# GpSimd's activation split moved between the two weight splits of each feed-forward tile

## The chip, the cores and the metric

The kernel runs on one core of a Trainium2 chip. The metric is device time in microseconds of one execution; the median of three runs of the kernel before is 1272.58 us (1271.19 to 1276.5).

## The reference

One layer of a streaming encoder on a sequence of 1024 positions with 1024 features. It has two sub-layers, and the change touches only the second, the gated feed-forward with a causal depthwise convolution of width 3:

```python
a, gate = split(h @ w_up, 2)          # 1024 -> 2 x 2816
a = conv3(a) + conv_b                 # along the sequence, per feature
x = x + g2 * ((gelu(a) * gate) @ w_down)
```

Everything is float32. The kernel multiplies in a reduced form of it (fp32r), with each operand split into a high part and the rest: hi*hi + hi*lo + lo*hi, three matmuls for one product.

## The kernel before

The sequence is taken in two halves of 512 positions (`h` = 0 and 1, 128x512 activations). The 2816 inner features are 22 tiles of 128, in three groups of 8, 8 and 6 tiles (`GROUPS`, L35). So there are 44 feed-forward tiles in all. For each tile TensorE runs two **weight units**: first the unit of the activated branch, into PSUM bank `u`, then the unit of the gate branch, into bank 4 + `u`. An up unit is 24 matmuls of 128x512 (8 tiles of the contraction, three matmuls each; `gemm`, L1904, its matmuls L1916, L1917 and L1919). After the tiles of a group come 8 down units, which multiply the group's activations with `w_down`: 24 matmuls each in the groups of 8 tiles and 18 in the group of 6. The first of them waits tile by tile for `act_lo_ready`.

Weights pass through a ring of two slots, unit n in slot n % 2. SyncE loads `w_raw` (`loads`, L526, it waits for the low part two units back), ScalarE copies it to the high part `w_hi` (`hi_in`/`split_hi`, L748, it waits until the unit two before has left the slot), GpSimd subtracts to give the rest, `w_lo` (`w_lo_unit`, L573 to L575), and TensorE begins a unit when `w_lo_ready` has counted it. So the low part of the next unit is made while the unit before it runs.

The activations of tile f take this way: ScalarE copies the first bank for the convolution and applies tap and bias (`conv_input`, L1151), VectorE adds two taps (L1780, L1784), ScalarE does GELU (L1168), VectorE multiplies with the gate branch (L1792, `act_f`, two buffers), ScalarE copies the product to `act_hi` (`act_split`, L1173), GpSimd subtracts to give `act_lo` (L732; L721 in the third group of the first half). Orders are written out by hand. ScalarE's for a tile is: `w_hi` of the next tile's first unit, `conv_input`, GELU, `w_hi` of the next tile's second (gate) unit, `act_hi`. GpSimd's is: `w_lo` of the next tile's first unit, `w_lo` of its gate unit, `act_lo` of this tile.

What lies beside this differs by stretch. In the first half VectorE also runs a search for key thresholds (`search_for`, L1449), 2.2 us of it by the kernel's own estimate between the second tap and the product, and more behind the product. In the third group of the first half, attention of late blocks runs beside the units: TensorE, ScalarE and VectorE have work of it between the steps, and GpSimd adds masks to biases (`late_masked_bias`, L679). In the second half there is nothing beside the feed-forward. At the start of each half the first tile is different: its two units run together while the normalised tiles are still being made (`first_up`, L2211), and the low parts of the next tile's two units are made meanwhile.

Of the kernel before, what the change touches and what calls it, by code (L numbers as in the profile page):

```python
# [20 lines left out]
ALU = mybir.AluOpType  # L21
# [56 lines left out]
def build(nc, a, out):  # L78
    with ExitStack() as ctx:
        def at(name, shape, offset):  # L80
            return nc.alloc_sbuf_tensor_at(name, shape, F32, offset=BASE + offset)

        def sem(name):
            return ctx.enter_context(nc.semaphore(name))
# [16 lines left out]
        act_hi = at("act_hi", [P, 8, HALF], RA)  # L101
        act_lo = at("act_lo", [P, 8, HALF], RA + 16384)
# [8 lines left out]
        act_f = at("act_f", [P, 2, HALF], RA + 57856)  # L111
# [119 lines left out]
        def r(ap):  # L231
            return ap.bitcast(F32R)
# [12 lines left out]
        def backwards(ap):  # L245

            *dims, (step, n) = ap.ap
            return bass.AP(tensor=ap.tensor, offset=ap.offset + step * (n - 1), ap=[*dims, [-step, n]])
# [114 lines left out]
        act_hi_ready = sem("act_hi_ready")  # L363
        act_lo_ready = sem("act_lo_ready")
# [17 lines left out]
        def half_base(h):  # L382
            return N_IN + N_HALF * h

        def group_bases(h):
            n, f, res = half_base(h) + N_OUT, 0, []
            for g, nf in enumerate(GROUPS):
                res.append((g, nf, n, n + 2 * nf, f))
                n += 2 * nf + KD
                f += nf  # L390
            return res
# [62 lines left out]
        def _(sp):  # L454
# [74 lines left out]
            def bias_slice(I):  # L529
# [4 lines left out]
                             ).then_inc(bias_slice_loaded[I % 2], 16)  # L534

            (_, _, nu1, _, _), (_, nf2, nu2, nd2, _) = group_bases(0)[1:]
            loads(N_IN + 2, nu1 - N_IN, 0)
            sp.wait_ge(y_turned, KD)
# [33 lines left out]
        def _(pool):  # L572
            def w_lo_unit(slot, ready, i=None):  # L573
                pool.wait_ge(w_hi_ready, ready)
                pool.tensor_tensor(r(w_lo[:, slot]), w_raw[:, slot], w_hi[:, slot],  # L575
                                   ALU.subtract).then_inc(w_lo_ready, 1)

            def lo(n):
                hi_t, lo_t = w_of(n)
                raw = w_raw[:, n % 2]  # L580
                pool.wait_ge(w_hi_ready, n + 1)
                if n == U_KIWI:
                    raw, hi_t, lo_t = raw[:, :, 64:], hi_t[:, :, 64:], hi_t[:, :, 64:]
                pool.tensor_tensor(r(lo_t), raw, hi_t, ALU.subtract).then_inc(w_lo_ready, 1)  # L584
# [77 lines left out]
            def tables_ready(h):  # L662
                pool.wait_ge(bias_masked, h + 1)
                pool.wait_ge(masks_ready, h + 1)

            def masked_bias(I):
                b, hd = I // HEADS, I % HEADS
                if I >= 10:
                    pool.wait_ge(dsa_biased, I - 1)
                pool.tensor_tensor(bias_e[:, I % 2, 0:P * (b + 1)], backwards(bias_0[:, hd, 0:P * (b + 1)]),  # L670
                                   score[:, SC[b]:SC[b] + P * (b + 1)], ALU.add).then_inc(bias_and_mask, 1)

            def late_masked_bias(I):
                b = I // HEADS
                if I % (2 * HEADS) == 0:
                    pool.wait_ge(masks_ready, b // 2)
                pool.wait_ge(bias_slice_loaded[I % 2], 16 * ((I - FIRST_LATE) // 2 + 1))
                t = bias_m[:, I % 2, 0:P * (b + 1)]
                pool.tensor_tensor(t, t, backwards(score[:, SC[b]:SC[b] + P * (b + 1)]), ALU.add).then_inc(bias_and_mask, 1)  # L679
# [10 lines left out]
            for h in range(2):  # L690
                nb = half_base(h)

                def pairs(base, count):
                    with pool.Fori(0, count, 1) as i:
                        for j in (2, 3):
                            w_lo_unit((base + j) % 2, base + j + 1 + 2 * i)


                if h == 0:
                    lo(N_IN + 1)  # L700
                    tables_ready(0)
                    pool.wait_ge(pool_done, 2)
                    pool.wait_ge(ada_rest_summed, 32)
                    for I in range(HEADS * 2, FIRST_LATE):
                        masked_bias(I)
                pairs(nb, N_OUT // 2 - 1)
                for j in range(2):
                    n = nb + N_OUT + j
                    pool.wait_ge(w_hi_ready, n + 1)
                    pool.tensor_tensor(r(up_lo[j][:]), w_raw[:, n % 2], up_hi[:, j], ALU.subtract).then_inc(w_lo_ready, 1)  # L710
                for g, nf, nu, nd, f0 in group_bases(h):
                    F = 2 + NF * h + f0
                    if (h, g) == (0, 2):
                        late_masked_bias(FIRST_LATE)
                        for f in range(nf):
                            for j in range(2):
                                late_masked_bias(FIRST_LATE + 2 * f + j + 1)
                                n = nu + 2 * f + j + 2
                                w_lo_unit(n % 2, n + 1)
                            pool.wait_ge(act_hi_ready, F + f + 1)  # L720
                            pool.tensor_tensor(r(act_lo[:, f]), act_f[:, f % 2], act_hi[:, f], ALU.subtract).then_inc(act_lo_ready, 1)  # L721
                        for k in range(KD):
                            if 2 * nf + k + 1 < FIRST_LATE:
                                late_masked_bias(FIRST_LATE + 2 * nf + k + 1)
                            w_lo_unit((nd + k + 2) % 2, nd + k + 3)
                        continue
                    with pool.Fori(0, nf // 2, 1) as i:
                        for u in range(2):
                            for j in (2, 3):
                                w_lo_unit((nu + j) % 2, nu + j + 1 + 2 * u + 4 * i)  # L730
                            pool.wait_ge(act_hi_ready, F + 1 + u + 2 * i)
                            pool.tensor_tensor(r(act_lo[:, u + 2 * i]), act_f[:, u], act_hi[:, u + 2 * i],  # L732
                                               ALU.subtract).then_inc(act_lo_ready, 1)
                    pairs(nd, KD // 2)
            pool.wait_ge(rms_kept, 2)
            for g in range(BY_POOL):
# [1640 lines left out]
```

## Time and profile before

| | before |
|---|---|
| median of three runs | 1272.58 us |
| the profiled execution's own time | 1272.06 us |
| its span, first to last instruction | 1270.0 us |
| PE busy (matmul) | 1214.0 us, 96% |
| VectorE, ScalarE, GpSimd busy | 707.0, 579.5, 622.6 us |
| mean granted TensorE clock | 0.982 |

The profile is of one execution; times are microseconds from the span's start. PE is TensorE's matmuls, PEld its weight loads (they run ahead of the matmuls), DVE VectorE, ACT ScalarE, POOL GpSimd, SP SyncE. The end of a matmul is modelled and matmuls overlap, so starts are compared rather than ends. A wait's "releaser" is what the engine waited for last.

### The profile page before, as it was taken

The numbers are of one execution on the slowest core, as the hardware profiler recorded it, in microseconds if no ns is written. First come the engines' busy times: TensorE is split into PE (matmuls) and PEld (weight loads), VectorE is DVE, ScalarE is ACT, GpSimd is POOL, SyncE is SP. The second block draws the span as 40 slices with busy tenths as digits, with TensorE's granted clock in tenths as the row PEclk, the third lists the DMA queues.
The fourth block names the chain that finished last, engine by engine and source line by source line (L and its number), as shares of the span: only waits on it lengthen the run. The fifth ranks groups of instructions, "written<-read, shape, count | busy, mean of one in ns | idle before, by whom it ended". The sixth has DMA issues, their size and how long they took to land.

```text
span 1270.0 us, 17299 instructions
## 1 busy us (share of the span) xinstructions
PE 1214.0 (96%) x5814; PEld 1005.2 (79%) x5814; DVE 707.0 (56%) x1406; ACT 579.5 (46%) x997; POOL 622.6 (49%) x315
## 2 busy tenths in 40 slices
PE   6898999987899999999999999999999999999997
PEld 5687788866788888888878887888888888888876
DVE  5944877987866898989983433353522111111223
ACT  5245666655843444234423665552544134422443
POOL 0045755874314355445545666334355445544555
PEclk8899999998999999999999999999999999999999
DMA  8657663550123122232224443324222222322223
GB/s 309 201 182 253 183 197 104 167 149 25 43 87 113 50 100 100 99 109 90 99 99 141 133 141 131 135 75 151 74 100 99 93 92 97 99 99 99 92 98 141
DMA packets 58664, 153.92 MB, mean 121 GB/s; under 512 B 6600, under 2 KB 20296, under 8 KB 58608
## 3 DMA queue, kind: packets, MB, share of 16 engines
q1 hardware_dynamic: 47760, 135.64, 31.2%
q10 hardware_dynamic: 10848, 17.57, 4.3%
q8 instruction: 31, 0.51, 0.2%
q14 instruction: 25, 0.20, 0.0%
HBM read 142.66 MB, written 10.52 MB: 121 GB/s over the span
## 4 chain that ended last, share of the span: by engine, by line
PE 42%; issue 24%; POOL 15%; DVE 11%; ACT 3%; DMA 3%; SPq 1%; ACTq 0%; POOLq 0%; DVEq 0%
PE ps L1916 10%; PE ps L1917 10%; PE ps L1919 10%; POOL w_lo L575 10%; DVE unread L1378 4%; POOL act_lo L732 3%; PE ps L2207 2%; DMA w_ada<-in_w_ada 1%; PE ps L1895 1%; PE ps L1896 1%; PE ps L1940 1%; PE ps L2196 1%; PE ps L2186 1%; PE ps L1900 1%; PE ps L1842 1%
## 5 line engine op out<-in xcount | busy, mean ns | idle before, releaser
L575 POOL TENSOR_TENSOR w_lo<-w_raw,w_hi 128x1024 fp32r<-128x1024 f32 x148 | 354.8, 2398 | 436.0 <-ACT w_hi L748 436.0
L1916 PE MATMUL ps<-h_hi,w_hi 128*128 128x512 f32 x896 | 354.9, 396 | 2.9 <-POOL w_lo L584 2.9
L1917 PE MATMUL ps<-h_lo,w_hi 128*128 128x512 f32 x896 | 350.2, 391 | 0.0
L1919 PE MATMUL ps<-h_hi,w_lo 128*128 128x512 f32 x896 | 331.4, 390 | 0.0
L748 ACT ACTIVATE w_hi<-w_raw 128x1024 fp32r<-128x1024 f32 x148 | 156.8, 1059 | 335.9 <-PE ps L1919 328.1
L1916 PEld LDWEIGHTS ps<-h_hi,w_hi 128*128 128x128 f32 x896 | 168.9, 188 | 38.1 <-POOL w_lo L584 3.7
L1919 PEld LDWEIGHTS ps<-h_hi,w_lo 128*128 128x128 f32 x896 | 168.4, 188 | 36.1
L1917 PEld LDWEIGHTS ps<-h_lo,w_hi 128*128 128x128 f32 x896 | 169.0, 189 | 32.4
L1780 DVE SCALAR_TENSOR_TENSOR ps<-conv_in,conv_w,ps 128x512 f32<-128x512 f32 x44 | 33.2, 754 | 207.2 <-ACT ps L1161 207.2
L1916 PE MATMUL ps<-act_hi,w_hi 128*128 128x512 f32 x352 | 140.2, 398 | 5.0 <-POOL act_lo L732 2.6
L1919 PE MATMUL ps<-act_hi,w_lo 128*128 128x512 f32 x352 | 137.6, 391 | 0.0
L1917 PE MATMUL ps<-act_lo,w_hi 128*128 128x512 f32 x352 | 137.4, 390 | 0.0
L1728 DVE SCALAR_TENSOR_TENSOR x<-ps,mod,x 128x512 f32<-128x512 f32 (+1 forms) x64 | 48.0, 751 | 159.6 <-PE ps L1919 159.4
L1378 DVE TENSOR_SCALAR_CACHE_REDUCE unread<-score,trial 128x640 uint8<-128x640 f32 (+1 forms) x124 | 130.6, 1077 | 2.2
L615 POOL TENSOR_TENSOR w_ada<-w_ada,cond 128x1024 f32<-128x1024 f32 x32 | 76.7, 2408 | 45.4 <-DMA w_ada<-in_w_ada 45.3
L1916 PEld LDWEIGHTS ps<-act_hi,w_hi 128*128 128x128 f32 x352 | 66.3, 188 | 20.3 <-POOL act_lo L732 5.1
L1919 PEld LDWEIGHTS ps<-act_hi,w_lo 128*128 128x128 f32 x352 | 66.2, 188 | 14.0
L1917 PEld LDWEIGHTS ps<-act_lo,w_hi 128*128 128x128 f32 x352 | 66.3, 188 | 12.6
L1361 DVE SCALAR_TENSOR_TENSOR score<-ps,wis,score 128x512 f32<-128x512 f32 (+3 forms) x70 | 46.0, 657 | 30.8 <-ACT ps L808 27.1
L732 POOL TENSOR_TENSOR act_lo<-act_f,act_hi 128x512 f32 x38 | 49.7, 1307 | 25.9 <-ACT act_hi L1173 25.7
L1168 ACT ACTIVATE conv_t<-ps 128x512 f32<-128x512 f32 x44 | 26.3, 598 | 70.6 <-DVE ps L1784 70.6
L808 ACT ACTIVATE ps<-ps 128x512 f32<-128x512 f32 (+3 forms) x80 | 38.9, 502 | 35.1 <-PE ps L1940 34.9
(262 smaller groups left out, 1856.5 us busy)
## 6 DMA issues: line engine op xcount, KB each, us to landing
w_raw<-in_w SPq DMA_DIRECT2D x173, 512.0 KB, 3.2
w_ada<-in_w_ada SPq DMA_DIRECT2D x48, 512.0 KB, 4.3
x_sb<-in_x SPq DMA_DIRECT2D x4, 1024.0 KB, 9.8
q_st<-qk_dram SPq DMA_DIRECT2D x32, 128.0 KB, 4.1
out<-fin_o ACTq DMA_DIRECT2D x14, 256.0 KB, 2.1
qi_st<-qi_dram ACTq DMA_DIRECT2D x18, 128.0 KB, 4.7
qk_dram<-qk_hi ACTq DMA_DIRECT2D x4, 512.0 KB, 2.7
qk_dram<-qk_lo ACTq DMA_DIRECT2D x4, 512.0 KB, 3.7
```

Source lines behind the costliest of these rows:

```text
L575: pool.tensor_tensor(r(w_lo[:, slot]), w_raw[:, slot], w_hi[:, slot], ALU.subtract).then_inc(w_lo_ready, 1)
L615: pool.tensor_tensor(t, t, cond[:], ALU.mult).then_inc(ada_weighted, 1)
L732: pool.tensor_tensor(r(act_lo[:, u + 2 * i]), act_f[:, u], act_hi[:, u + 2 * i], ALU.subtract).then_inc(act_lo_ready, 1)
L748: act.activation(r(w_hi[:, slot]), w_raw[:, slot], ACT.Copy).then_inc(w_hi_ready, 1)
L808: act.activation(ps[:, 4 + i % 4, 0:n], ps[:, 4 + i % 4, 0:n], ACT.Relu, scale=IDX_DIM ** -0.5).then_inc(relu_ready, 1)
L1361: dve.scalar_tensor_tensor(out=dst, in0=ps[:, 4 + i % 4, 0:n], scalar=wgt, in1=dst, op0=ALU.mult, op1=ALU.add).then_inc(scores_added, 1)
L1378: dve.tensor_scalar(unread[:, b % 2, 0:P * (b + 1)], sc_of(b), limit, None, op, ALU.add, accum_out=found[:, b - HB:b - HB + 1]).then_inc(k ...
L1728: dve.scalar_tensor_tensor(out=o, in0=ps[:, bank], scalar=gate, in1=o, op0=ALU.mult, op1=ALU.add).then_inc(residual_added, 1)
L1780: dve.scalar_tensor_tensor(out=ps[:, u], in0=conv_in[:, u, 1:HALF + 1], scalar=conv_w[:, w_row, 1:2], in1=ps[:, u], op0=ALU.mult, op1=ALU. ...
L1916: pe.matmul(ps[:, bank], r(hi_t[:, kk]), r(xh(kk)), start=(i == 0), stop=False)
L1917: pe.matmul(ps[:, bank], r(hi_t[:, kk]), r(xl(kk)), start=False, stop=False)
L1919: mm = pe.matmul(ps[:, bank], r(lo_t[:, kk]), r(xh(kk)), start=False, stop=last_k)
```

## The change

GpSimd's subtraction for `act_lo` of a tile is issued before the `w_lo` subtraction of the next tile's gate unit, not behind it, in the third group of the first half (written out) and in the loop of all other groups. No other engine's program changes, and GpSimd does the same instructions.

```diff
@@ third group of the first half
                             for j in range(2):
                                 late_masked_bias(FIRST_LATE + 2 * f + j + 1)
+                                if j == 1:
+                                    pool.wait_ge(act_hi_ready, F + f + 1)
+                                    pool.tensor_tensor(r(act_lo[:, f]), act_f[:, f % 2], act_hi[:, f],
+                                                       ALU.subtract).then_inc(act_lo_ready, 1)
                                 n = nu + 2 * f + j + 2
                                 w_lo_unit(n % 2, n + 1)
-                            pool.wait_ge(act_hi_ready, F + f + 1)
-                            pool.tensor_tensor(r(act_lo[:, f]), act_f[:, f % 2], act_hi[:, f], ALU.subtract).then_inc(act_lo_ready, 1)
@@ all other groups
                     with pool.Fori(0, nf // 2, 1) as i:
                         for u in range(2):
-                            for j in (2, 3):
-                                w_lo_unit((nu + j) % 2, nu + j + 1 + 2 * u + 4 * i)
+                            w_lo_unit(nu % 2, nu + 3 + 2 * u + 4 * i)
                             pool.wait_ge(act_hi_ready, F + 1 + u + 2 * i)
                             pool.tensor_tensor(r(act_lo[:, u + 2 * i]), act_f[:, u], act_hi[:, u + 2 * i],
                                                ALU.subtract).then_inc(act_lo_ready, 1)
+                            w_lo_unit((nu + 1) % 2, nu + 4 + 2 * u + 4 * i)
```

## Rows read from the trace of the kernel before

**Rows 1.** Waits of PEld: engine line waited for, total us, times, longest us

```profile
PEld ps L1916 <- POOL act_lo L732: 5.1, 5, 1.9
...
PEld ps L1916 <- POOL w_lo L575: 0.5, 1, 0.5
```

**Rows 2.** Timeline, one second-half tile: start, duration, engine, line, operation [idle before]

```profile
1070.98 0.61 ACT L1173 ACTIVATE act_hi<-act_f 128x512 f32 x1
...
1071.15 2.39 POOL L575 TENSOR_TENSOR w_lo<-w_raw,w_hi 128x1024 fp32r<-128x1024 f32 x1 [3.04 <-ACT w_hi L748]
1073.51 1.30 POOL L732 TENSOR_TENSOR act_lo<-act_f,act_hi 128x512 f32 x1
...
1075.04 0.19 PEld L1916 LDWEIGHTS ps<-h_hi,w_hi 128*128 128x128 f32 x1
```

**Rows 3.** Timeline, first tile of the first half

```profile
434.99 0.63 ACT L1173 ACTIVATE act_hi<-act_f 128x512 fp32r<-128x512 f32 x1 [2.54 <-DVE act_f L1792]
...
435.83 1.29 POOL L732 TENSOR_TENSOR act_lo<-act_f,act_hi 128x512 f32 x1 [12.69 <-ACT act_hi L1173]
437.07 2.40 POOL L575 TENSOR_TENSOR w_lo<-w_raw,w_hi 128x1024 fp32r<-128x1024 f32 x1
...
434.03 0.19 PEld L1919 LDWEIGHTS ps<-h_hi,w_lo 128*128 128x128 f32 x1
434.26 0.19 PEld L1916 LDWEIGHTS ps<-h_hi,w_hi 128*128 128x128 f32 x1
```

**Rows 4.** Timeline, the one weight load that waited for a low part in this loop

```profile
443.10 2.41 POOL L575 TENSOR_TENSOR w_lo<-w_raw,w_hi 128x1024 fp32r<-128x1024 f32 x1 [3.62 <-ACT w_hi L748]
...
445.55 0.19 PEld L1916 LDWEIGHTS ps<-h_hi,w_hi 128*128 128x128 f32 x1 [0.46 <-POOL w_lo L575]
445.66 0.19 PEld L1917 LDWEIGHTS ps<-h_lo,w_hi 128*128 128x128 f32 x1
```

**Rows 5.** Timeline, first tile of the second half

```profile
910.85 0.63 ACT L1173 ACTIVATE act_hi<-act_f 128x512 fp32r<-128x512 f32 x1 [0.96 <-DVE act_f L1792]
...
911.40 0.19 PEld L1916 LDWEIGHTS ps<-h_hi,w_hi 128*128 128x128 f32 x1
```

**Rows 6.** Windows: PEclk is the third number from the end

```profile
41.50:48.00 6.50, 6.45 (x16) 5.08 (x17) 6.32 (x11) 1.15 (x1) 0.31 (x1) 0.55 0.81 224
784.00:789.00 5.00, 4.83 (x18) 4.23 (x19) 1.44 (x2) 2.91 (x6) 4.79 (x3) 0.66 0.53 204
...
1227.00:1229.00 2.00, 1.43 (x6) 1.21 (x7) 0.27 (x1) 0.43 (x1) 0.52 (x1) 1.00 0.71 250
```

**Rows 7.** Timeline, the weight loads at those three places, each with its wait

```profile
41.55 0.29 PEld L1895 LDWEIGHTS ps<-h_hi,w_first 128*128 128x128 f32 x1 [4.06 <-DVE h_lo L1279]
...
784.17 0.19 PEld L1916 LDWEIGHTS ps<-act_hi,w_hi 128*128 128x128 f32 x1 [2.29 <-POOL act_lo L721]
...
1227.57 0.19 PEld L1916 LDWEIGHTS ps<-act_hi,w_hi 128*128 128x128 f32 x1 [1.86 <-POOL act_lo L732]
```

**Rows 8.** Timeline, a tile beside the search: first group, then second group, first half

```profile
475.33 0.63 ACT L1173 ACTIVATE act_hi<-act_f 128x512 f32 x1 [1.19 <-DVE act_f L1792]
...
478.09 0.19 PEld L1916 LDWEIGHTS ps<-h_hi,w_hi 128*128 128x128 f32 x1
...
563.18 0.63 ACT L1173 ACTIVATE act_hi<-act_f 128x512 f32 x1 [1.59 <-DVE act_f L1792]
...
565.55 0.19 PEld L1916 LDWEIGHTS ps<-h_hi,w_hi 128*128 128x128 f32 x1
```

**Rows 9.** Timeline, third tile of the third group, first half

```profile
729.76 0.61 ACT L1173 ACTIVATE act_hi<-act_f 128x512 fp32r<-128x512 f32 x1
...
733.45 0.19 PEld L1916 LDWEIGHTS ps<-h_hi,w_hi 128*128 128x128 f32 x1
```

**Rows 10.** The loop's weight loads by SyncE (L526): from issue to landing

```profile
DMA to landing us min/median/max: 3.0/3.2/5.1
```

**Rows 11.** All `act_lo` subtractions of L732: durations in ns, min/median/max

```profile
L732 POOL TENSOR_TENSOR act_lo<-act_f,act_hi x38: 1260/1296/1805, 435.8 to 1226.3; 128x512 f32 x38
```

## The prediction

> **What bounds the kernel now.** I looked first at the table of engine times: matmuls are in flight 96% of the span, so what matters is whether TensorE is made to wait. The waits of its weight loads come next [rows 1], since a unit starts with a weight load. In the whole run they waited once, 0.5 us, for a low part from the loop in question, and six times for `act_lo`, each time in the first down unit of a group: five times for 5.1 us together, and once, in the third group of the first half, 2.29 [rows 7], 7.4 in all. So the weight splits are almost free today, and the little that GpSimd costs sits at six group ends. Last comes the timeline of one plain tile [rows 2]: how long before TensorE needs it is the gate unit's low part there? GpSimd begins it at 1071.15 and the load that needs it comes at 1075.04; it has ended at 1073.54, 1.5 us early. `act_lo`, 1.30 us, follows and nobody waits for it inside a group. That 1.5 us is the cover the change spends: in front of the low part it puts `act_lo` and, more, the wait for `act_hi`, which hangs on VectorE's product.
>
> **The new chain.** From the start of `act_hi` on ScalarE to the gate unit's first weight load there are three steps. One tile of before shows the first two in the new order, because there `act_lo` happened to be followed at once by a low part [rows 3]: `act_hi` starts at 434.99, `act_lo` at 435.83, the low part at 437.07 and lasts 2.40. A weight load that waits starts 0.04 after the low part's end (443.10 + 2.41, then 445.55) [rows 4]. Sum: 0.84 + 1.24 + 2.40 + 0.04 = 4.52 us after `act_hi` starts. Of a late start TensorE recovers 0.11: the next weight load came 0.11 behind the late one instead of the usual 0.23 [rows 3, 4]. So stall = (`act_hi` start + 4.52) - (due load) - 0.11, where the due load is the row of before.
>
> **Second half, plain tiles.** `act_hi` 1070.98 + 4.50 (its copy is 0.02 shorter there) = 1075.48, due 1075.04 [rows 2]: 0.44 late, stall 0.35. Product, copies and due time all follow the end of the gate unit there, so every tile pays the same. Twenty tiles: 7.0. The last tile of the third group is worse: its down unit has 18 matmuls, so the next unit is due 6 matmuls of 0.23, 1.4, earlier: 0.35 + 1.4 = 1.7. Together 8.7.
>
> **First tile of each half.** The next gate unit's low part was ready long before; now it waits for the first tile's whole activation chain. First half: 434.99 + 4.52 - 434.26 - 0.11 = 5.1 [rows 3]. Second: 910.85 + 4.52 - 911.40 - 0.11 = 3.9 [rows 5]. Together 9.0. After a wait of 4.06 us the granted clock averaged 0.55 for 6.5 us (at the lower level, 1.2 GHz, most of it), which loses 0.45 x 6.5 = 2.9; after 2.29 us it was 0.66 for 5 us, 1.7 lost; after 1.86 us it stayed at 1.00 [rows 6, 7]. The two stalls lie nearest the first of these: 2 x 2.9 = 5.8, with 1.7 each as the lower end and nothing excluded below the row of 2.29.
>
> **First half, beside the search.** There `act_hi` is late, for VectorE does search work between the taps and the product. First group: 475.33 + 4.52 - 478.09 - 0.11 = 1.65; second group: 563.18 + 4.52 - 565.55 - 0.11 = 2.04 [rows 8]. It isn't paid in every tile, though. The late chain starts from the end of the tile's first unit, and a stall s moves the gate unit and everything due after it by s, but not that chain. So the next tile's stall is 1.65 - s, with the plain 0.35 as floor: stalls go in pairs. First group, seven tiles after the first: 0.35, 1.30, 0.35, 1.30, 0.35, 1.30, 0.35 = 5.3. Second group, eight: 2.04, 0.35, 1.69, 0.35, 1.69, 0.35, 1.69, 0.35 = 8.5. The first of them means an idle load of 2.2 us, nearest the row of 2.29 [rows 7]: 1.7 for the clock. Together 15.5.
>
> **Third group, first half.** Here the units are longer but ScalarE is behind as well. The third tile gives 729.76 + 4.50 - 733.45 = 0.81 late [rows 9], 0.7 stall; there are five such tiles, and I take 0.65 for the mean, 3.2. The down unit still waits some 0.5 for its last `act_lo`, and 0.1 for the next low part: 3.8 together. The mask additions that stand between keep their places relative to the first low part; SyncE's queue (weights, then a bias slice) waits for a low part that is 2 us later, with longer units to cover it, so I cost it at nothing; without that cover a weight load takes 3.2 us to land [rows 10].
>
> **What it removes.** `act_lo` comes before the down unit needs it: five of the six waits go and most of the sixth (the rest is counted above), 7.4 less 6 x 0.15 that a load of a running stream idles or recovers, 6.5; the 0.3 behind the old 0.46 wait [rows 4] is overlaid; and the 1.7 of clock behind the 2.29 wait goes. Together -8.5.
>
> **Nothing else.** The ring's load for a slot starts when its low part is done. That is later, but it then has a whole unit, 24 x 0.23 = 5.5 us, before ScalarE may copy it, and needs 3.2 [rows 10]; if it took the longest seen, 5.1, a few would just be late. VectorE's wait for `act_lo` two tiles back only eases.
>
> The moved subtraction now runs closer to VectorE's work, so does it slow down? Its 38 rows have a median of 1.296 us and one at 1.805 [rows 11], so I take no change. The Trainium skill (GPSIMD Engine Reference, Specifications) says that GpSimd shares its SBUF interfaces with VectorE and that they contend when VectorE runs an instruction in a two-port mode or with two SBUF inputs. By that rule each of the 22 first-half subtractions could cost the 0.5 of the slow row, in pairs half of it, and the sum would be 22 x 0.25, some 5 us, more; of the rows only one in 38 agrees.
>
> **Sum.** 8.7 + 9.0 + 5.8 + 15.5 + 3.8 - 8.5 = 34.3. The profiled execution took 1272.06, 0.5 below the median shown; 1272.06 + 34.3 = 1306.4, rounded **1306 us**, slower by 2.7%. About 0.5% (6.4 us) is what a measurement of this kernel can tell from no change.
>
> **The rivals.**
> *The clock falls behind the middle stalls too.* Seven stalls lie between 1.3 and 1.7, and the clock held after 1.86 but not after 2.29 [rows 6, 7]; here such stalls recur every other tile. Seven times 1.7 is 11.9: 1318 us. Against it speaks the 1.86 row, which is one case. The Trainium skill (TensorE: Matmul & The Clock Gate, HAM oscillation) describes a kernel that paid the slow clock again at every wait between blocks of matmuls; by that rule this would be the likeliest case, and here only waits of 2.29 and more agree. Chance 0.14.
> *No pairs.* If VectorE's product slips with the stall, every search tile pays in full: 7 x 1.65 + 8 x 2.04 = 27.9 instead of 13.8: 1320 us. For it: VectorE is nearly full there. Against: a stall gives it time, and its taps follow the first unit. Chance 0.08.
> *Only the first tiles pay.* If GpSimd's hand-over were half a microsecond quicker than in rows 3 and VectorE caught up in the longer first tile, the steady tiles would be covered: 9.0 + 5.8 - 8.5 = +6.3, 1278 us. Rows 8 miss by four times as much. Chance 0.07.
> *Faster.* The gain at the group ends alone: `act_lo` no longer delays the down units, -8.5, 1264 us, 0.7% faster. It decides if the low part still arrives in time everywhere, that is if `act_hi` starts 4.5 us or more ahead of the due load. Plain tiles have 4.06, first tiles 0.55 or less; 1.5 us of cover would have had to be 2. That the change does nothing would need GpSimd to run its program out of order, and rows 2 and 3 show it start each subtraction as the one before it ends. Chance 0.02.
>
> **How the numbers follow.** My forecast has 0.67, with its own range 1297 to 1314 (clock behind the first tiles 1.7 or 2.9, hand-over 0.1 either way over some 40 tiles, third group 1 to 6). With the four rivals at 0.31, and 0.02 for no visible change, the range reaches up over the clock case and most of the unpaired one, and down half-way to the first-tile case: 1290 to 1321. Faster 0.02; same 0.06 (the remainder and half of the 1278 case, which lies at the bound); slower 0.92.
>
> **What would show it.** Weight loads should wait for the low part of L575 some forty times, about 34 us with the idle ends, not once; their longest waits, near 5 and 4 us, in the second tile of each half, with a clock near 0.55 behind; the waits for `act_lo` nearly gone. In the second half a plain tile should take 0.35 more than before; in the search tiles waits should alternate. GpSimd's busy time should stay. I'm wrong if the low part's waits stay under 10 us, or if weight loads wait for DMA, or if the stalls beside the search are equal.

## The result, and the profile after

The changed kernel takes **1304.76 us** (median of 4, 1302.29 to 1310.37) against 1271.88 for the kernel before on the same chip (median of 4): 1.0242 times as long, with a 95% interval of 1.0209 to 1.0276. Its profiled execution took 1306.4 us, with a span of 1304.4 and a mean granted clock of 0.977.

The page of the changed kernel, parts 1 and 2:

```profile
span 1304.4 us, 17299 instructions
...
PE 1231.7 (94%) x5814; PEld 1009.8 (77%) x5814; DVE 708.1 (54%) x1406; ACT 579.4 (44%) x997; POOL 621.3 (48%) x315
...
PEclk7999999988998999999999999999999999999999
```

GpSimd does the same work (621.3 us, before 622.6) and so do VectorE and ScalarE. What has grown is the time in which TensorE stands. The page's PE busy hides part of it: a plain tile of the second half takes 11.24 us in place of 10.88, and the page counts 11.17 of them as busy, for the ends of matmuls are modelled. So the waits of the weight loads are what to read. These, which before [rows 1] had one wait of 0.5 us for a low part, are now (engine and line <- what it waited for: total us, times, longest):

```profile
PEld ps L1918 <- POOL w_lo L575: 34.8, 39, 5.2
```

The line numbers have moved by two: L1918 is the L1916 of before, L733 and L720 are `act_lo`, L750 `w_hi`. The waits for `act_lo`, 7.4 us in six before, are down to 0.50 and 0.18. So the change does what it says: it takes the short waits at the ends of the groups away and puts 39 waits for the low part in their place. The weight loads that waited, from the timeline of PEld (start, duration, engine, line, operation, idle time before it and what ended it):

```profile
443.30 0.29 PEld L1918 LDWEIGHTS ps<-h_hi,w_hi 128*128 128x128 f32 x1 [5.23 <-POOL w_lo L575]
455.93 0.19 PEld L1918 LDWEIGHTS ps<-h_hi,w_hi 128*128 128x128 f32 x1 [0.56 <-POOL w_lo L575]
468.05 0.19 PEld L1918 LDWEIGHTS ps<-h_hi,w_hi 128*128 128x128 f32 x1 [1.35 <-POOL w_lo L575]
479.38 0.19 PEld L1918 LDWEIGHTS ps<-h_hi,w_hi 128*128 128x128 f32 x1 [0.56 <-POOL w_lo L575]
491.49 0.19 PEld L1918 LDWEIGHTS ps<-h_hi,w_hi 128*128 128x128 f32 x1 [1.35 <-POOL w_lo L575]
...
582.54 0.19 PEld L1918 LDWEIGHTS ps<-h_hi,w_hi 128*128 128x128 f32 x1 [2.18 <-POOL w_lo L575]
593.83 0.19 PEld L1918 LDWEIGHTS ps<-h_hi,w_hi 128*128 128x128 f32 x1 [0.52 <-POOL w_lo L575]
606.37 0.19 PEld L1918 LDWEIGHTS ps<-h_hi,w_hi 128*128 128x128 f32 x1 [1.78 <-POOL w_lo L575]
617.68 0.19 PEld L1918 LDWEIGHTS ps<-h_hi,w_hi 128*128 128x128 f32 x1 [0.56 <-POOL w_lo L575]
...
937.51 0.19 PEld L1918 LDWEIGHTS ps<-h_hi,w_hi 128*128 128x128 f32 x1 [3.94 <-POOL w_lo L575]
...
961.65 0.19 PEld L1918 LDWEIGHTS ps<-h_hi,w_hi 128*128 128x128 f32 x1 [0.49 <-POOL w_lo L575]
```

The two long ones are the first tiles of the halves. Beside the search (468 to 618) short and long waits alternate. In the second half every plain tile waits 0.49 to 0.57. The chain that makes them, in the timeline of one plain tile, as in [rows 2] of before:

```profile
957.15 0.61 ACT L1175 ACTIVATE act_hi<-act_f 128x512 f32 x1
...
957.96 1.28 POOL L733 TENSOR_TENSOR act_lo<-act_f,act_hi 128x512 f32 x1 [4.11 <-ACT act_hi L1175]
...
959.21 2.40 POOL L575 TENSOR_TENSOR w_lo<-w_raw,w_hi 128x1024 fp32r<-128x1024 f32 x1
```

From the start of `act_hi` (957.15) to the weight load that waited (961.65, above) are 4.50 us, and GpSimd, which before began the low part as soon as `w_hi` was there [rows 2], sat idle 4.11 us until `act_hi` let it go on.

**The ledger.** ScalarE copies every weight unit once (`w_hi`), in the same order in both kernels, so the start of the n-th copy after, less that of the n-th before, is the delay gathered up to there. The two ends of one stretch, rows of the timeline of ScalarE, before:

```profile
435.53 1.05 ACT L748 ACTIVATE w_hi<-w_raw 128x1024 fp32r<-128x1024 f32 x1
...
456.75 1.06 ACT L748 ACTIVATE w_hi<-w_raw 128x1024 fp32r<-128x1024 f32 x1 [1.78 <-PE ps L1919]
```

and after:

```profile
439.39 1.04 ACT L750 ACTIVATE w_hi<-w_raw 128x1024 fp32r<-128x1024 f32 x1
...
467.16 1.06 ACT L750 ACTIVATE w_hi<-w_raw 128x1024 fp32r<-128x1024 f32 x1 [3.00 <-PE ps L1921]
```

The delay is 3.86 at the first pair and 10.41 at the second, so the stretch cost 6.55. All stretches, beside the forecast:

| stretch | forecast, us | measured, us |
|---|---|---|
| all that lies ahead of the first feed-forward tile | 0 | +3.9 |
| first tile, first half: stall and clock | 5.1 + 2.9 | 6.55 |
| other seven tiles of the first group, end | +5.3, one end wait off | +4.45 |
| second group: eight tiles, clock, end | +8.5 + 1.7, one end wait off | +7.5 |
| third group with its end | about 0 | -0.1 |
| first tile, second half: stall and clock | 3.9 + 2.9 | 5.4 |
| rest of the second half, three ends | +8.7, three end waits off | +6.7 |

The first line isn't the change's: those instructions are the same in both kernels, and the first matmul of the first feed-forward tile already starts 3.8 us later (421.60, before 417.84). In the experiments below the same stretch came out between 1.6 us shorter and 10.3 longer than in the profiled execution of before. From the first feed-forward tile on the change costs **30.5 us** in this execution (34.35 less 3.86).

### The profile page after: what moved, and what is told of

It is laid out like the page before. It is cut to its first block, busy times and chain, and to the rows that moved or that the text cites. A ratio compares the mean times of both kernels' runs of the same rounds, so it can differ in the third digit from the quotient of the medians.

```text
span 1304.4 us, 17299 instructions
## 1 busy us (share of the span) xinstructions
PE 1231.7 (94%) x5814; PEld 1009.8 (77%) x5814; DVE 708.1 (54%) x1406; ACT 579.4 (44%) x997; POOL 621.3 (48%) x315
## 4 chain that ended last, share of the span: by engine, by line
PE 56%; issue 12%; POOL 11%; ACT 9%; DVE 6%; DMA 3%; ACTq 1%; SPq 1%; POOLq 0%; DVEq 0%
PE ps L1918 16%; PE ps L1919 15%; PE ps L1921 15%; POOL w_lo L575 9%; ACT w_hi L750 2%; ACT act_hi L1175 2%; DVE unread L1380 1%; DMA w_raw<-in_w 1%; DMA w_ada<-in_w_ada 1%; PE ps L1897 1%; PE ps L1898 1%; PE ps L1942 1%; PE ps L1844 1%; PE ps L2209 1%; PE ps L1902 1%
## 5 line engine op out<-in xcount | busy, mean ns | idle before, releaser
L1918 PE MATMUL ps<-h_hi,w_hi 128*128 128x512 f32 x896 | 360.0, 402 | 22.2 <-POOL w_lo L575 17.3
L750 ACT ACTIVATE w_hi<-w_raw 128x1024 fp32r<-128x1024 f32 x148 | 156.7, 1059 | 384.9 <-PE ps L1921 378.5
L1918 PEld LDWEIGHTS ps<-h_hi,w_hi 128*128 128x128 f32 x896 | 169.2, 189 | 70.8 <-POOL w_lo L575 34.1
L1918 PE MATMUL ps<-act_hi,w_hi 128*128 128x512 f32 x352 | 140.1, 398 | 3.7 <-POOL w_lo L575 3.1
L733 POOL TENSOR_TENSOR act_lo<-act_f,act_hi 128x512 f32 x38 | 49.1, 1292 | 196.2 <-ACT act_hi L1175 196.2
L1918 PEld LDWEIGHTS ps<-act_hi,w_hi 128*128 128x128 f32 x352 | 66.2, 188 | 19.1 <-issue 3.1
L1794 DVE TENSOR_TENSOR act_f<-conv_t,ps 128x512 f32<-128x512 f32 x44 | 30.5, 692 | 50.2 <-PE ps L1921 30.6
```

What stands on the lines that cost most here:

```text
L750: act.activation(r(w_hi[:, slot]), w_raw[:, slot], ACT.Copy).then_inc(w_hi_ready, 1)
L1794: dve.tensor_tensor(act_f[:, u], conv_t[:, u], ps[:, 4 + u], ALU.mult).then_inc(act_ready, 1)
L1918: pe.matmul(ps[:, bank], r(hi_t[:, kk]), r(xh(kk)), start=(i == 0), stop=False)
```

## The experiments

In each experiment the medians carry the scatter of the early stretch, so that the ledger, taken from the first feed-forward tile on, is the sharper reading. "Changed" is the kernel after the change.

**1. Each stretch by itself.** Three kernels make the change in one place only: in the loop with `h == 1`, in the loop with `h == 0`, and in the written-out third group. The loop stands twice then, first in the new order and then in the old (here for the second half):

```diff
-                    with pool.Fori(0, nf // 2, 1) as i:
...
+                    if h == 1:
+                        with pool.Fori(0, nf // 2, 1) as i:
...
+                    else:
+                        with pool.Fori(0, nf // 2, 1) as i:
...
```

The second half alone:

> Change in the second half alone. Theory: first tile 5.4 us (stall 3.7, clock 1.7), twenty plain tiles 0.36 each and 1.75 at the short down unit, less 2.5 for the three waits for the activations' low part that go: 12.1 us, 1284 us; the clock is at 1.00 but for some 3 to 4 us behind the one long stall. Rival (only first tiles pay): 5.4 - 2.5, 1275 us.

Measured: 1285.07 us, 1.0105 times before (1.0068 to 1.0142). The ledger comes to the second half without a delay (-0.6), its first tile costs 6.56 (changed: 5.4), and every plain tile after it 0.36 or 0.37.

The first two groups of the first half alone:

> Change in the first two groups of the first half alone. Theory: first tile 6.6, then stalls in pairs whose sums are 1.65 (first group) and 2.04 (second), less the two waits that go: 18.5 us, 1290 us; waits alternate near 0.55 and 1.35 to 1.75 in the idle of weight loads. Rival (no pairs, every search tile pays in full): 6.6 + 27.9 - 1.8, 1305 us. Rival (only the first tile pays): 1277 us.

Measured: 1288.63, 1.0131 (1.0078 to 1.0183). The ledger has 18.7 for these groups (changed: 18.5). The waits alternate as in the changed kernel. The third group, left in the old order here, came out 1.55 shorter than before by itself: the wait of its first down unit for `act_lo` is the 2.29 of [rows 7] again, but the clock, which had averaged 0.66 behind it [rows 6], stayed up (timeline of PEld, then window; PEclk is the third number from the end):

```profile
801.30 0.19 PEld L1925 LDWEIGHTS ps<-act_hi,w_hi 128*128 128x128 f32 x1 [2.29 <-POOL act_lo L721]
```

```profile
801.00:806.00 5.00, 4.70 (x28) 4.12 (x29) 2.61 (x3) 2.93 (x6) 4.94 (x3) 1.00 0.69 211
```

The third group alone:

> Change in the third group of the first half alone. Theory: five stalls of about 0.5 us (2.6) are given back by the last tile, whose 2.3 us wait and slow clock go (2.6): no change, 1272 us, with the waits there in the trace and the wait for the activations' low part gone. Rival (the waits are paid and the gain at the end is lost to the next wait): 1274.5 us. Rival (the early subtraction is a net gain here): 1269.5 us.

Measured: 1271.75, 0.9993 (0.9972 to 1.0013). Its five weight loads that wait for the low part idle for 0.50, 0.58, 0.38, 0.47 and 0.67 us, 2.6 in all, and the ledger has 2.6 back at the group's end.

What follows: the parts add up. 18.7, about nothing and 13.3 make 32.0, where the changed kernel has 30.5, and 1.1 of that difference is the first tile of the second half.

**2. A longer chain.** VectorE's search is shared out round the product: 2.2 us by the kernel's own estimate ahead of it, 4.6 behind. Here the two shares are swapped, with the same work in sum, so that each search tile's chain is 2.4 longer by that estimate.

```diff
-   up(F + f, f0 + f, f % 2, nu + 2 + 2 * f, lambda: search_for(2.2))
-   search_for(4.6)
+   up(F + f, f0 + f, f % 2, nu + 2 + 2 * f, lambda: search_for(4.6))
+   search_for(2.2)
```

> The changed kernel with the search's two shares swapped: 4.6 us (by the kernel's estimate, two steps) between the taps and the product, 2.2 (one step) behind; the same search in all. So the copy to act_hi is some 3 us later. Theory (pairs): the pair sums become about 4.35 and 5.1 us, one long and one short stall in turn; +2.7 in the first tile, +20 in the two groups, and the clock falls behind seven long stalls, 1.65 each: 1304.8 + 34, 1339 us. Rival (no pairs): every search tile pays 2.7 to 3 us more, 15 of them, and the clock behind each: 1374 us. Rival (the search is not what delays the chain): 1305 us.

Measured: 1339.82, 1.0509 (1.046 to 1.0558). The waiting loads, in the timeline of PEld:

```profile
460.21 0.19 PEld L1918 LDWEIGHTS ps<-h_hi,w_hi 128*128 128x128 f32 x1 [0.57 <-POOL w_lo L575]
474.77 0.19 PEld L1918 LDWEIGHTS ps<-h_hi,w_hi 128*128 128x128 f32 x1 [3.80 <-POOL w_lo L575]
487.64 0.19 PEld L1918 LDWEIGHTS ps<-h_hi,w_hi 128*128 128x128 f32 x1 [0.50 <-POOL w_lo L575]
502.26 0.19 PEld L1918 LDWEIGHTS ps<-h_hi,w_hi 128*128 128x128 f32 x1 [3.85 <-POOL w_lo L575]
```

In the first group the long waits grow from 1.35 to between 3.4 and 3.9 and the short ones hardly: only every second tile pays for what is added to VectorE. That is the pairing, and the rival in which every tile pays is out. The ledger adds 4.9 to 7.0 us for each long wait, more than the wait, since the clock now falls behind it (windows behind the 3.80 above and behind one of 4.80 in the second group; PEclk is the third number from the end):

```profile
475.00:480.00 5.00, 5.00 (x16) 3.91 (x16) 4.69 (x15) 0.60 (x1) 2.06 (x1) 0.66 0.64 209
630.00:636.00 6.00, 5.58 (x13) 4.43 (x14) 5.79 (x13) 0.60 (x1) 2.70 (x2) 0.50 0.51 175
```

**3. First tiles in the old order.** The changed kernel, with the first tile of each half left as before (written out ahead of the loop, `act_rest` being the wait and the subtraction):

```diff
...
+                    if g == 0:
+                        w_lo_unit(nu % 2, nu + 3)
+                        w_lo_unit((nu + 1) % 2, nu + 4)
+                        act_rest(0, 0)
+                        w_lo_unit(nu % 2, nu + 5)
+                        act_rest(1, 1)
+                        w_lo_unit((nu + 1) % 2, nu + 6)
-                    with pool.Fori(0, nf // 2, 1) as i:
+                    with pool.Fori(1 if g == 0 else 0, nf // 2, 1) as i:
...
```

> Change kept in all tiles but the first of each half, which goes back to the old order. Theory (three prices: first tiles 6.6 and 5.4 us with the clock behind them, search tiles in pairs, plain tiles 0.36 each): the two first-tile stalls go, but the first search tile behind then pays 1.65 in place of 0.35, so some 11 us less than the changed kernel: 1294 us, 22 above the kernel before; waits of weight loads for the low part fall from 35 to about 27 us. Rival (only the first tiles pay, the rest is covered or noise): at or below the kernel before, 1266 to 1272 us.

Measured: 1302.43 (1294.31 to 1306.01), 1.02 (1.0148 to 1.0252). In the second half the expectation held: its first tile costs 0.0. In the first half the stall didn't go, it moved on to the next tile (timeline of PEld):

```profile
459.09 0.29 PEld L1928 LDWEIGHTS ps<-h_hi,w_hi 128*128 128x128 f32 x1 [3.86 <-POOL w_lo L575]
```

with 6.0 us in the ledger, almost the 6.55 of the changed kernel, since the clock fell behind it too (0.60 from 459 to 466). The expectation had 1.65 for this tile, so of the 8 us by which the median missed, 4.4 are this; the rest is within the scatter of the early stretch, which is 10.1 longer in the profiled execution than before.

The row that I should have read stands in the timeline of ScalarE of before, the second tile of the half:

```profile
444.62 0.63 ACT L1173 ACTIVATE act_hi<-act_f 128x512 fp32r<-128x512 f32 x1 [1.60 <-DVE act_f L1792]
```

Its low part is due at about 445.1 (445.55 less the wait of [rows 4]), and 444.62 + 4.52 - 445.1 - 0.11 = 3.9, which is what was measured.

**4. Two tiles in the old order.** To see whether the stall is a fixed charge or the lag of VectorE, which is largest at the start of the half and runs down: the same, with `act_rest(1, 1)` behind the last `w_lo_unit` too in the first half.

> The changed kernel with the first two tiles of the first half, and the first of the second, in the order of before. With one tile in the old order the first stall had moved on to the second tile (an idle load of 3.9 us). If a late product is what sets it, it moves on again to the third tile, by the rows of before act_hi there starts at 454.34 and the low part is due at about 456.5: 454.34 + 4.52 - 456.5 - 0.11 = 2.25 us of stall, then pairs from 0.35. First group from the third tile: 2.25 + 0.35 + 1.3 + 0.35 + 1.3 + 0.35 - 0.4 = 5.5, up to 7.2 with the clock behind it, where the changed kernel has 11.0. Rival, the whole 6 us follows whichever tile comes first: an idle load near 4 again and 11 in the group. Rival, it vanishes: 3.3.

Measured: 1293.04, 1.016 (1.0106 to 1.0213). The stall moves on again and shrinks (timeline of PEld):

```profile
445.18 0.19 PEld L1931 LDWEIGHTS ps<-h_hi,w_hi 128*128 128x128 f32 x1 [0.46 <-POOL w_lo L575]
458.45 0.19 PEld L1931 LDWEIGHTS ps<-h_hi,w_hi 128*128 128x128 f32 x1 [2.48 <-POOL w_lo L575]
471.36 0.19 PEld L1931 LDWEIGHTS ps<-h_hi,w_hi 128*128 128x128 f32 x1 [0.53 <-POOL w_lo L575]
```

(the 0.46 is the wait that before had too, [rows 4]). The first group from the third tile on costs 7.1, at the upper end of the 5.5 to 7.2 expected: the wait of 2.48 is 3.99 in the ledger, since the clock fell behind it (windows):

```profile
460.00:464.00 4.00, 4.00 (x12) 3.13 (x11) 3.24 (x9) 0.60 (x1) 0.75 (x1) 0.58 0.66 229
464.00:468.00 4.00, 4.00 (x19) 3.29 (x19) 2.01 (x5) 1.58 (x2) 0.35 (x1) 1.00 0.00 0
```

0.42 of 4 us is 1.7. The lateness of the chain belongs to VectorE's schedule, and it is paid by whichever tile first waits for it.

**5. TensorE kept busy in the long gaps.** The changed kernel, with idle matmuls (128x128, into an unused bank) in front of the gate unit that waits, first 24, then 12 of them:

```diff
...
                            gemm((nu + j) % 2, KD, [(bank, lambda kk: h2_hi[:, kk], lambda kk: h2_lo[:, kk])],
                                 nu + j + 3, (signal, F))
+                            if j == 0:
+                                turn_over(24)
...
```

> The changed kernel with 24 matmuls of 128x128 into an unused bank between the two units that stand around the first-tile stall of each half, some 2.9 us of work inside stalls of 5.0 and 3.7 us. Nothing else changes; the filler's results are not read. Theory (the clock behind each of the two stalls costs 1.6 to 1.7 us of its own): the granted clock stays at 1.00 behind them and the time falls by 3.3 us against the changed kernel, to 1301.5 us, while the chain that ends the stall stays where it was. Rival (the prediction's price of 2.9 each): 1299 us. Rival (the clock costs nothing there, or the filler lies on the path): 1305 us or more.

Measured: 1307.18, 1.0266 (1.0213 to 1.032). The clock stays at 1.00 behind both gaps, but the filler was mis-sized: an idle matmul of float32 shows as two rows, so the 24 are 48 rows that take 5.5 us in the timeline of PE,

```profile
931.71 5.52 PE L1844 MATMUL ps<-ident 128*128 128x128 f32 x48
```

so it was longer than the gap of 3.9 and became the path itself. There the price of the clock can't be read from it. In the first half the filler is about as long as the gap of 5.2, and the tile costs 5.5 in the ledger in place of 6.55: at least 1.0 of that was the clock. With half of it:

> The changed kernel with half as many idle matmuls as the filler before: 12 in front of the gap of the first tile of each half, some 2.7 us of passes in a gap of 5 and 4. If the clock fell because TensorE stood still, the loss of 1.6 and 1.7 us behind the two gaps goes: the first tiles cost 5.0 and 3.7 us against the kernel before (changed kernel: 6.55 and 5.4), the windows behind them show a clock near 1.00, the loads' waits there are 2.7 us shorter. Rival, the lost clock belongs to the changed order and not to the gap: first tiles stay at 6.5 and 5.4. Time about 3.3 us below the changed kernel, which its scatter nearly hides; the trace decides.

Measured: 1301.61, 1.0236 (1.017 to 1.0303). In the second half the gap is down to 1.05 us, and what is behind it runs at full clock (windows; PEclk is the third number from the end):

```profile
932.00:938.00 6.00, 5.14 (x34) 4.48 (x34) 1.51 (x2) 3.03 (x6) 5.62 (x3) 1.00 0.25 85
938.00:944.00 6.00, 6.00 (x28) 4.99 (x27) 0.69 (x1) 1.58 (x2) 1.07 (x1) 1.00 0.27 92
```

where the changed kernel has

```profile
937.00:944.00 7.00, 6.49 (x21) 5.20 (x22) 1.40 (x2) 0.60 (x1) 2.79 (x2) 0.76 0.44 150
```

The first tile costs 3.85 there instead of 5.42. That is the stall without the clock, and the clock was 1.6 of the changed kernel's price, and 2.7 (6.56 less 3.85) in the execution of the second-half-only kernel. The Trainium skill (TensorE: Matmul & The Clock Gate, HAM oscillation) describes this case, a clock that goes down in a wait between blocks of matmuls and has to be earned again, and this pair of windows agrees. In the first half 2.33 us of gap were left, and the clock went all the same (windows):

```profile
441.00:442.00 1.00, 1.00 (x3) 0.73 (x3) 0.96 (x3) 0.00 (x0) 1.00 (x1) 0.50 0.85 229
442.00:443.00 1.00, 1.00 (x4) 0.79 (x3) 1.00 (x3) 0.60 (x1) 0.32 (x1) 0.50 0.73 295
```

so nothing was won there (6.85, changed 6.55). The change's cost falls by 0.6 us in all, from 30.5 to 29.9: one first tile gains 1.6, the other loses 0.3, and the third group scatters by 0.8. What I expected is confirmed for one of the two.

**6. A version that keeps the gain.** From the kernel before, not the changed one: the order of the low parts stays, and VectorE makes `act_lo` where it has room. That is all tiles of the second half and the last tile of the first two groups of the first; in the third group GpSimd's last subtraction is moved ahead, and only that one. VectorE's part of the edit:

```diff
...
                    dve.tensor_tensor(act_f[:, u], conv_t[:, u], ps[:, 4 + u], ALU.mult).then_inc(act_ready, 1)
+                    if rest is not None:
+                        dve.wait_ge(act_hi_ready, f + 1)
+                        dve.wait_ge(act_lo_ready, f)
+                        dve.tensor_tensor(r(act_lo[:, rest]), act_f[:, u], act_hi[:, rest],
+                                          ALU.subtract).then_inc(act_lo_ready, 1)
...
```

> From the kernel before, the waits at the group ends alone: in the second half VectorE, which idles there, does the subtraction for act_lo of all tiles in place of GpSimd; in the first two groups of the first half VectorE does that of the last tile of a group; in the third group only the last tile's subtraction is moved ahead on GpSimd. Every weight split keeps its old place. Theory (the six waits of 7.4 us and the slow clock behind one of them are the only price of act_lo, and none of these moves delays a weight split but the last): the second half gains 2.5, the third group 2.6, the other two ends 0.4 and 1.0: 6.5 us, 1265.4 us. Rival (the down unit then waits for something else at the same ends): 1272 us. Rival (two engines subtracting at once slow each other: the weight split of 2.39 us grows by 0.5): no change of the time by itself, since it is covered by 1.5 us, but the rows show it.

Measured: **1265.92 us** (1264.51 to 1268.02, 12 runs) against 1272.03, 0.9943 (0.9923 to 0.9962): 0.6% faster than the kernel before. The ledger gains at the ends of the groups: 0.41, 1.28 and 2.6 in the first half, 0.41, 0.40 and 0.67 in the second. Two waits are left of VectorE's subtraction, and they are of its own making (groups of `act_lo` and `w_lo` by line: count, ns min/median/max):

```profile
L1811 DVE TENSOR_TENSOR act_lo<-act_f,act_hi x24: 693/2252/2356, 509.2 to 1220.2; 128x512 f32 x22, 128x512 fp32r<-128x512 f32 x2
```

```profile
L575 POOL TENSOR_TENSOR w_lo<-w_raw,w_hi x148: 2355/2397/2468, 372.2 to 1253.4; 128x1024 fp32r<-128x1024 f32 x148
```

VectorE's subtraction takes 0.69 us alone and 2.25 in the middle. The timeline says why: first a pair that overlaps, then one that doesn't.

```profile
1056.43 2.39 POOL L575 TENSOR_TENSOR w_lo<-w_raw,w_hi 128x1024 fp32r<-128x1024 f32 x1 [3.04 <-ACT w_hi L763]
1057.12 2.24 DVE L1811 TENSOR_TENSOR act_lo<-act_f,act_hi 128x512 f32 x1 [1.06 <-ACT act_hi L1188]
...
908.33 0.69 DVE L1811 TENSOR_TENSOR act_lo<-act_f,act_hi 128x512 f32 x1 [0.92 <-ACT act_hi L1188]
909.61 2.40 POOL L575 TENSOR_TENSOR w_lo<-w_raw,w_hi 128x1024 fp32r<-128x1024 f32 x1 [12.71 <-ACT w_hi L763]
```

GpSimd ends at 1058.82 and VectorE 0.54 later, at 1059.36, close to the 0.69 that its work takes: it stood still until GpSimd was done, while GpSimd's 2.39 is what it takes elsewhere. The same at 509.22, where it overlaps less: 1.44 us, and again it ends 0.55 behind GpSimd. The Trainium skill (SBUF — State Buffer, SBUF: two separate sides) calls the port pair that the two engines share an exclusive lock: whoever starts first has it for the whole instruction. These rows agree. Only in the last tile of all did it reach TensorE with 1.2 us, since the down unit is due early there.

## Why the prediction was right

**The chain.** 4.52 us from `act_hi` to the load: measured 4.50 in the plain tile (957.15 to 961.65), 4.52 in a search tile (463.53 to 468.05), 4.45 in the two first tiles. Everything else rests on it, so the method, to read two steps of the new order in a tile that happened to run so already [rows 3], carried the forecast.

**Second half.** 0.35 a tile forecast (0.44 less 0.11 is 0.33), 0.36 or 0.37 measured in 17 tiles and 0.42 in the other three; the tile ahead of the short down units 1.7, measured 1.75. Sum 8.7, measured 9.2.

**First tiles.** The stalls, 5.1 and 3.9, hold: the idle times are 5.23 and 3.94, and the second half without the clock costs 3.85. The clock was mis-sized in the step "The two stalls lie nearest the first of these: 2 x 2.9": in the changed kernel it took about 1.3 in the first half (the delay grows by 6.41 over the next two copies, 5.1 of it stall; the window from 443.3 to 447 reads 0.62) and 1.6 in the second, near the lower end that I named (1.7). But it isn't a constant: the second half's first tile paid 2.7 in another kernel. So 1.7 was as good a choice as 2.9, and what lies between them belongs in the range, where it was.

**Pairs.** s = base - (stall before) forecast 1.30 and 0.35 in turn, and 2.04, then 0.35 and 1.69. Measured, tile by tile in the ledger of the changed kernel: 1.24, 0.43, 1.27, 0.45, 0.38, 1.09 in the first group (its last two swap the pattern, because VectorE's lag shifts at its end: in the kernel before, `act_hi` of the seventh tile starts 9.9 us after the one of the sixth, instead of 10.9), and 2.07, 0.40, 1.65, 0.44, 1.66, 0.44, 1.61, 0.65 in the second. The sums are 5.14, with 0.28 for the second tile, against 5.3, and 8.9 against 8.5.

**The clock behind the first search stall of the second group.** 1.7 forecast, nothing measured: the window behind the 2.18 us reads 1.00.

```profile
582.00:588.00 6.00, 5.46 (x24) 4.52 (x25) 5.83 (x14) 2.01 (x4) 2.86 (x2) 1.00 0.51 175
```

The step that failed is "an idle load of 2.2 us, nearest the row of 2.29": the length came out right, but 2.29 had cost the clock [rows 6, 7] and 2.18 didn't, here and in the five experiments that kept that tile in the new order. Nor does the row of 2.29 repeat itself: the same wait cost nothing in the kernel of the first two groups (experiment 1).

**Third group, and what was removed.** Five stalls of 0.29 to 0.65 against a mean of 0.65, 2.5 in all against 3.2; the end gave 2.6 back. The other ends gave 0.41, 1.42, 0.41, 0.40 and 1.68. All in all the removal was worth 7.0, with the new wait at the end of the third group taken off and 0.1 for the old wait of [rows 4], against 8.5 less 0.6, so it was mis-sized by 0.9, and 0.65 of that lies at the third group's end: wait and clock of [rows 7] together should have given 3.2 net and gave 2.6. The clock's 1.7 in that credit isn't paid in every execution, as experiment 1 shows.

**The sum.** The change cost 30.5 us in the profiled execution, and I had 34.3. Too dear were the clock in the first tiles (2.9) and in the second group (1.7), the third group (0.7) and the first group (0.2); too favourable were the removal (0.9), the second half (0.5) and the second group's stalls (0.4). That closes the difference of 3.8. The profiled execution still took the 1306.4 of my sum, because its early stretch was 3.9 longer, which isn't the change's; the median of four is 1304.8. The mechanisms are shown, and agreement to two microseconds is luck.

**The rivals.** No clock fell behind the middle stalls of the changed kernel (windows at 1.00), though it does fall there once they are 3.4 and more (experiment 2; the third long wait of its first group is 3.43). So at this length what the prediction drew from the Trainium skill (TensorE: Matmul & The Clock Gate, HAM oscillation) for that rival isn't borne out. Pairs are confirmed by experiment 2. The steady tiles weren't covered. A gain at the ends exists and is 6 us, but not by this order.

**What I overlooked.** I took the search tile of [rows 8] for all seven, but the second tile of the half is later by far (3.9, experiment 3). The forecast didn't suffer, because the first stall covers it (3.9 less 5.1 is below the floor), but the expectation of experiment 3 did.

**The moved subtraction.** The 5 us that the prediction had as a possible price by the Trainium skill's rule (GPSIMD Engine Reference, Specifications) didn't come: all 38 of the loop's subtractions in the changed kernel (by line, ns min/median/max) are as before.

```profile
L733 POOL TENSOR_TENSOR act_lo<-act_f,act_hi x38: 1266/1290/1431, 439.7 to 1258.8; 128x512 f32 x38
```

The slow row of before isn't chance, though. It and the slowest row of after are the only ones of the two kernels that overlap one step of VectorE's search, `score<-score,sign`, which had begun first (two of these in a row; before, then after):

```profile
639.67 1.75 DVE L1418 TENSOR_SCALAR score<-score,sign 128x896 f32<-128x896 f32 x2
640.73 1.80 POOL L732 TENSOR_TENSOR act_lo<-act_f,act_hi 128x512 f32 x1 [0.47 <-ACT act_hi L1173]
```

```profile
660.64 1.34 DVE L1420 TENSOR_SCALAR score<-score,sign 128x896 f32<-128x896 f32 x2
661.70 1.43 POOL L733 TENSOR_TENSOR act_lo<-act_f,act_hi 128x512 f32 x1 [5.35 <-ACT act_hi L1175]
```

Both subtractions end 1.1 us behind VectorE's step (642.53 after 641.42, 663.13 after 661.98), however much of it they overlapped. So the contention is there, but only this step met the subtraction, once in each kernel. In the kernel before it made the wait at the second group's end 0.5 longer: that load started at 642.59, right behind the slow subtraction.

## What to carry to other kernels

An engine that makes operands for two consumers in turn should, as here, take the one whose input is ready first: an instruction put ahead of another brings its wait along, and the work behind it pays for that wait, not for the 1.3 us of the instruction. Read the lead of the producer in the trace (here 1.5 us) and set it against the whole new chain from the input that is late, and look at the first round of each stage by itself. When a late chain doesn't move with the stall that it makes, the price is paid once and then every other time, so don't multiply one tile's stall by the number of tiles.

## What was not expected of the hardware

- **VectorE stands still for GpSimd.** With two operands in SBUF, its subtraction of 128x512 took 0.69 us alone and 2.25 (median of 24) when GpSimd's subtraction of two operands had begun before it; GpSimd lost nothing. VectorE's multiply with one operand in PSUM took 0.69 to 0.73 in the kernel before, the fourteen times with a GpSimd subtraction running all through it as much as the others. The reverse shows too, in two rows: GpSimd's subtraction of 128x512, else 1.3, took 1.80 and 1.43 when VectorE's `score<-score,sign` had begun before it.
- **Where the clock falls isn't a matter of the gap's length alone.** It stayed at full speed behind an idle load of 2.18 in the changed kernel, and went to half behind 2.33 (experiment 5) and 2.48 (experiment 4). Behind one and the same wait of 2.29, at the end of the third group, it went to half before [rows 6, 7] and in the second-half-only kernel, 0.66 over 5 us in both, and stayed at 1.00 in the kernel of the first two groups (experiment 1). What it cost behind one and the same stall went from 1.6 to 2.7 us between executions.
